# Score, mask and key transpose of the linear-attention chunk loop issued one chunk ahead

**Trace summary.** How to read it: one execution, slowest core, us unless ns; L and a number is a source line. 1 busy time by engine, 2 the same in 40 slices (tenths; PEclk the granted TensorE clock), 3 DMA queues, 4 the chain that set the end, 5 groups by cost and what they waited for, 6 DMA issues and landing times.

```text
span 3959.1 us, 41319 instructions; the slowest of 8 cores (3929.1 to 3959.1 us)
## 1 busy us (share of the span) xinstructions
PE 2437.1 (62%) x11964; PEld 1109.6 (28%) x11964; DVE 1556.6 (39%) x2699; ACT 1116.4 (28%) x2112; POOL 530.6 (13%) x497
## 2 busy tenths in 40 slices
PE   2554553654545333899983044678887592799983
PEld 1222221322222111344431022233333241344431
DVE  1332323333333233254443643275757232244543
ACT  2342433433424212412121012133334362312121
POOL 0010110000101000000012510032323130000013
PEclk9676775766756555999996556655656795899996
DMA  7001001010010235222224004100000345222213
GB/s 123 11 22 32 11 22 32 1 32 11 22 32 11 70 111 132 40 33 38 37 62 126 7 6 113 46 1 1 1 1 1 70 141 123 53 33 33 43 53 128
DMA packets 94184, 184.72 MB, mean 47 GB/s; under 512 B 18784, under 2 KB 53616, under 8 KB 93680
## 3 DMA queue, kind: packets, MB, share of 16 engines
q1 hardware_dynamic: 63312, 133.79, 11.1%
q0 software_dynamic: 30656, 48.29, 7.9%
HBM read 186.26 MB, written 44.07 MB: 58 GB/s over the span
## 4 chain that ended last, share of the span: by engine, by line
PE 49%; DMA 14%; ACT 10%; issue 10%; DVE 10%; POOL 6%; SPq 1%; DVEq 0%; ACTq 0%; POOLq 0%
PE psu_u L35 17%; PE psd_u L35 11%; PE b_u L35 9%; DMA xt_u<-xa_p 8%; POOL xo_u L35 4%; PE bq_u L35 3%; PE psZ_u L35 2%; ACT L35 2%; PE bE_u L35 2%; PE psU_u L35 2%; DVE ogb_u L35 1%; POOL bgB_u L35 1%; PE psY_u L35 1%; DVE ssum_u L35 1%; SPq L35 1%
## 5 line engine op out<-in xcount | busy, mean ns | idle before, releaser
L35 PE MATMUL psu_u<-hT_u,wu_u 128*128 128x512 bf16 (+1 forms) x2560 | 495.6, 355 | 66.5 <-ACT ar_u L35 66.5
L35 PE MATMUL psd_u<-wd_u,aT_u 128*128 128x512 bf16 (+1 forms) x2176 | 494.0, 386 | 33.6 <-DVE facc_u L35 33.3
L35 ACT ACTIVATE ar_u<-psu_u 128x512 bf16<-128x512 f32 (+1 forms) x320 | 164.8, 522 | 731.5 <-PE psu_u L35 696.0
L35 DVE TENSOR_TENSOR facc_u<-psd_u,facc_u 128x1024 f32<-128x1024 f32 (+1 forms) x238 | 291.2, 1223 | 115.8 <-PE psd_u L35 115.7
L35 PEld LDWEIGHTS psu_u<-hT_u,wu_u 128*128 128x128 bf16 x2560 | 225.9, 101 | 338.2 <-issue 115.0
L35 PE MATMUL b_u<-win_u,hT_u 128*64 128x512 bf16 x1056 | 266.9, 414 | 62.7 <-ACT sr_u L35 62.6
L35 PEld LDWEIGHTS psd_u<-wd_u,aT_u 128*128 128x128 bf16 (+1 forms) x2176 | 203.0, 99 | 314.3 <-issue 114.7
L35 DVE TENSOR_TENSOR aT_u<-ar_u 128x512 bf16<-128x512 bf16 (+1 forms) x320 | 120.7, 381 | 427.8 <-ACT ar_u L35 425.6
L35 PE MATMUL psu_u<-ufm_u,sel_u 128*128 128x256 bf16 x512 | 238.4, 628 | 9.5 <-DMA sel_u<-sel 9.5
L35 ACT ACT_TABLE_LOAD x134 | 171.9, 1283 | 227.4 <-PE b_u L35 74.6
L35 PE MATMUL b_u<-v_u,att_u 64*64 64x256 bf16 x132 | 48.4, 366 | 256.7 <-DVE att_u L35 256.7
(11 more groups left out here) (247 smaller groups left out, 3677.3 us busy)
## 6 DMA issues: line engine op xcount, KB each, us to landing
xt_u<-xa_p SPq DMA_DIRECT2D x96, 512.0 KB, 4.4
xa_p<-xo_u SPq DMA_DIRECT2D x48, 512.0 KB, 3.3
wu_u<-w_up POOLq DMA_DIRECT2D x32, 512.0 KB, 5.9
wd_u<-w_down POOLq DMA_DIRECT2D x16, 1024.0 KB, 8.0
xt_u<-xp SPq DMA_DIRECT2D x32, 256.0 KB, 6.3
xr_u<-xp SPq DMA_DIRECT2D x16, 512.0 KB, 6.6
S_u<-sg SPq DMA_DIRECT2D x8, 1024.0 KB, 9.9
glas<-Sn_u SPq DMA_DIRECT2D x8, 1024.0 KB, 4.4
```

The costliest lines, as they stand in the source:

```text
L35: return lambda e: getattr(e, method)(*a, **k)
```

**Timings so far.**

- time, median of 3 runs: 3942.74 us (3937.59 to 3949.27)
- the profiled execution's own time: 3960.62 us
- its span, slowest core: 3959.1 us (cores 3929.1 to 3959.1)
- PE busy: 2437.1 us, 62%
- DVE busy: 1556.6 us, 39%
- ACT busy: 1116.4 us, 28%
- POOL busy: 530.6 us, 13%
- 300 to 600 us (GLA): PE, DVE, ACT busy: 156.98, 94.00, 107.16 us; granted clock 0.69
- 600 to 900 us (GLA): PE, DVE, ACT busy: 152.10, 95.14, 107.98 us; granted clock 0.66

**Task.**

```python
att = jnp.where(mask, jnp.einsum('nbhtk,nbhsk->nbhts', q_in, k_in), 0.0)
o_intra = jnp.einsum('nbhts,nbhsv->nbhtv', att, v)
u = jnp.einsum('nbhsk,nbhsv->nbhkv', k * jnp.exp(b_last - bcum), v)
def step(h, inp):
    d, uu = inp
    return d[..., None] * h + uu, h
h_final, h_prev = lax.scan(step, h0.astype(jnp.float32), (decay, u))
o_inter = jnp.einsum('nbhtk,nbhkv->nbhtv', q * jnp.exp(bcum), h_prev)
```

**Change tried.** A new function `p1_stage(c)` issues score, transpose, mask and copy for all four heads of a chunk. It is called for chunk 0 ahead of the loop, and for chunk c+1 at the start of chunk c. `att` and `kds` get eight buffers in place of two; the score takes 256 columns of its bank and the transposed key 512, one part for each head.

```diff
--- before.py
+++ after.py
@@ -898,21 +898,32 @@
                 postnorm_res(env, psm[0:n, :], ["bv0/psv", "bv1/psv"], n, gpost, "gpost", xr_[0:n, :], "xr0", xo_[0:n, :], f"xo{k2}", eng2="pool")
                 store(dst_ap, xo_[0:n, :], f"xo{k2}", f"xo{k2}")
 
+            def p1_stage(c):
+                c0, c1 = c * 64, (c + 1) * 64
+                k = c % 2
+                for h in range(H):
+                    P.op("pe", I("matmul", psa[0:64, h * 64:(h + 1) * 64], lhsT=kin[:, h, c0:c1], rhs=qin[:, h, c0:c1], start=True, stop=True), reads=["kin", "qin"], writes=[f"bq0/psa{h}"])
+                    P.op("pe", I("transpose", out=psK[0:64, h * 128:(h + 1) * 128], in_=kdec[:, h, c0:c1], identity=idt[:, :]), reads=["kdec", "ident"], writes=[f"bq1/psK{h}"])
+                for h in range(H):
+                    P.op("dve", I("tensor_tensor", out=att[k * H + h][0:64, :], in0=psa[0:64, h * 64:(h + 1) * 64], in1=maskT[0:64, :], op=ALU.mult), reads=[f"bq0/psa{h}", "maskT"], writes=[f"att{k}_{h}"])
+                    P.op("act", I("copy", out=kds[k * H + h][0:64, :], in_=psK[0:64, h * 128:(h + 1) * 128]), reads=[f"bq1/psK{h}"], writes=[f"kds{k}_{h}"])
+
+            p1_stage(0)
             for c in range(nct):
                 c0, c1 = c * 64, (c + 1) * 64
+                if c + 1 < nct:
+                    p1_stage(c + 1)
                 for h in range(H):
-                    i2 = (c * H + h) % 2
+                    k = c % 2
+                    att_h, kds_h = att[k * H + h], kds[k * H + h]
+                    attn, kdsn = f"att{k}_{h}", f"kds{k}_{h}"
                     vh = vt[0:64, c, h * DV:(h + 1) * DV]
-                    P.op("pe", I("matmul", psa[0:64, 0:64], lhsT=kin[:, h, c0:c1], rhs=qin[:, h, c0:c1], start=True, stop=True), reads=["kin", "qin"], writes=["bq0/psa"])
-                    P.op("dve", I("tensor_tensor", out=att[i2][0:64, :], in0=psa[0:64, 0:64], in1=maskT[0:64, :], op=ALU.mult), reads=["bq0/psa", "maskT"], writes=[f"att{i2}"])
-                    P.op("pe", I("transpose", out=psK[0:64, 0:128], in_=kdec[:, h, c0:c1], identity=idt[:, :]), reads=["kdec", "ident"], writes=["bq1/psK"])
-                    P.op("act", I("copy", out=kds[i2][0:64, :], in_=psK[0:64, 0:128]), reads=["bq1/psK"], writes=[f"kds{i2}"])
                     if not sample:
-                        P.op("pe", [I("matmul", pso[0:64, h, :], lhsT=att[i2][0:64, :], rhs=vh, start=True, stop=False),
+                        P.op("pe", [I("matmul", pso[0:64, h, :], lhsT=att_h[0:64, :], rhs=vh, start=True, stop=False),
                                     I("matmul", pso[0:64, h, :], lhsT=qe[:, h, c0:c1], rhs=Sbf[:, h, :], start=False, stop=True)],
-                             reads=[f"att{i2}", "v", "qe", f"Sbf{h}"], writes=[f"bo{h // 2}/pso{h}"])
+                             reads=[attn, "v", "qe", f"Sbf{h}"], writes=[f"bo{h // 2}/pso{h}"])
                         pu = psu[h % 2]
-                        P.op("pe", I("matmul", pu[:, :], lhsT=kds[i2][0:64, :], rhs=vh, start=True, stop=True), reads=[f"kds{i2}", "v"], writes=[f"bu/psu{h % 2}"])
+                        P.op("pe", I("matmul", pu[:, :], lhsT=kds_h[0:64, :], rhs=vh, start=True, stop=True), reads=[kdsn, "v"], writes=[f"bu/psu{h % 2}"])
                         di = h * NCH + c
                         P.op("dve", I("scalar_tensor_tensor", out=S[:, h, :], in0=S[:, h, :], scalar=decay[:, di, 0:1], in1=pu[:, :], op0=ALU.mult, op1=ALU.add),
                              reads=[f"S{h}", "decay", f"bu/psu{h % 2}"], writes=[f"S{h}"])
@@ -926,10 +937,10 @@
                             load(S0[:, bs, :], f"S0_{hf}", T["sg"][bs, h, :, :].rearrange("b k v -> k b v"), sem=f"S0_{hf}")
                         P.op("dve", I("tensor_tensor", out=qeM[:, :, :], in0=colmask[:, :, :], in1=qe[:, h:h + 1, 0:64].broadcast_to([128, NB, 64]), op=ALU.mult),
                              reads=["qe", "colmask"], writes=["qeM"])
-                        P.op("dve", I("tensor_tensor", out=kdM[0:64, :, :], in0=kds[i2][0:64, :].rearrange("p (o k) -> p o k", o=1).broadcast_to([64, NB, 128]),
+                        P.op("dve", I("tensor_tensor", out=kdM[0:64, :, :], in0=kds_h[0:64, :].rearrange("p (o k) -> p o k", o=1).broadcast_to([64, NB, 128]),
                                       in1=rowmask[0:64, :].rearrange("p (b o) -> p b o", o=1).broadcast_to([64, NB, 128]), op=ALU.mult),
-                             reads=[f"kds{i2}", "rowmask"], writes=["kdM"])
-                        P.op("pe", I("matmul", pso[0:64, h, :], lhsT=att[i2][0:64, :], rhs=vh, start=True, stop=False), reads=[f"att{i2}", "v"], writes=[f"bo{h // 2}/pso{h}"])
+                             reads=[kdsn, "rowmask"], writes=["kdM"])
+                        P.op("pe", I("matmul", pso[0:64, h, :], lhsT=att_h[0:64, :], rhs=vh, start=True, stop=False), reads=[attn, "v"], writes=[f"bo{h // 2}/pso{h}"])
                         for hf in range(2):
                             bs = slice(hf * HB_, (hf + 1) * HB_)
                             P.op("act", I("copy", out=S0bf[:, bs, :], in_=S0[:, bs, :]), reads=[f"S0_{hf}"], writes=[f"S0bf_{hf}"])
@@ -986,7 +997,7 @@
                 bq1b = bq1.bitcast(BF16)
                 W["banks"] = {"psT": bq0b[:, 512:1024].rearrange("p (k t) -> p k t", k=8), "psTo": bA, "psq": [bq0[:, 0:256], bq1[:, 0:256]],
                               "psv": [b23[:, 0:512], b23[:, 512:1024]], "psm": b23, "psu": [bE[:, 0:256], bE[:, 256:512]],
-                              "psa": bq0[:, 0:64], "psK": bq1b[:, 0:128], "pso": b67}
+                              "psa": bq0[:, 0:256], "psK": bq1b[:, 0:512], "pso": b67}
                 m01p = sb("m01p", [128, 1024], F32)
                 load(m01p[:, :], "m01", T["m01p"])
                 maskTp = sb("maskTp", [64, 64], F32)
@@ -1012,8 +1023,8 @@
                     tl["v"] = sbx("v", [64, ntok // 64, D], BF16)
                     tl["sr"] = sbx("sr", [64, ntok // 64, D], BF16)
                     tl["decay"] = sbx("decay", [128, HNmax, 1], F32)
-                    tl["att"] = [sbx(f"att{i}", [64, 64], BF16) for i in range(2)]
-                    tl["kds"] = [sbx(f"kds{i}", [64, 128], BF16) for i in range(2)]
+                    tl["att"] = [sbx(f"att{i}", [64, 64], BF16) for i in range(2 * H)]
+                    tl["kds"] = [sbx(f"kds{i}", [64, 128], BF16) for i in range(2 * H)]
                     tl["sq"] = sbx("sq", [64, D], F32)
                     tl["ssum"] = sbx("ssum", [64, 3, H], F32)
                     tl["osb"] = sbx("osb", [64, D], F32)
```

**Forecast.** The prediction took a serial round trip between TensorE, VectorE and ScalarE in the prompt's chunk loop as the bound. Savings of 77 and 6 us less a 12 us charge gave net 71 us, so 3872 us, range 3848 to 3905.

**Outcome.** Faster: a run takes 1.7% less time than it did.

The kernel took 3875.55 us (median of 8 runs, 3868.65 to 3880.84). The ratio to the kernel before is 0.9827, with a 95% interval of 0.9814 to 0.984. On 3942.74 us that is 68 us less, 63 to 73. The forecast was 3872 us, 71 us less, with a range of 3848 to 3905. Every ratio in this document compares runs without a half of the chip slowed at a lower clock, and those of the experiments are against runs of the kernel before taken beside them, whose median was 3952.8 us; so the experiments are to be compared by their ratios.

The account below looks back on a forecast made before the run.

Parts of the forecast that it names:

- A serial round between engines, none of them full, sets the pace: Prompt's chunk loop: a serial round trip between TensorE, VectorE and ScalarE sets the pace, 1.92 us between heads' state updates.
- Heads 1.1 us apart afterwards: Rounds between heads after the change: matmul 0.39, update 0.48 and two handoffs about 0.2, in all 1.1 us a head.
- The two handoffs of a round: Between increment matmul and state update in each head's round: about 0.2 us for both handoffs.
- The four masks: Start of a chunk, after the gating: four masks in one go take 0.84 us before the first update.
- 4.6 us from the gating to the last update, and 3.2 us saved in chunks 1 to 3: Chunks 1 to 3 of each tile: 7.8 us becomes 4.6, saving 3.2 us, 24 times, 77 us.
- The further gain of the last chunk: Last chunk of each tile, with no masks to make: 0.8 us more saved, 8 times, 6 us.
- 1.5 us lost in each tile's first chunk, 12 us in all: First chunk of each tile: two batches before its first update, charged 1.5 us, 8 times, 12 us.
- The total, 71 us: Whole kernel: net saving of 71 us, to 3872 us; chance of faster 0.93.
- A lower granted clock under the denser matmuls: Projections between the small matmuls: lower clock costs more than rounds give back, then about 3965 us; chance of slower 0.03.

**Why the prediction was right.**

**The main cause.** The kernel went from 3942.74 to 3875.55 us because two pieces of independent work left the serial round between heads. Before, two loops of equal length tied each head to the one before it. One ran over VectorE: state update, then the mask of the next head in the same queue, then three matmuls, 1.92 us. The other ran over ScalarE: state update, cast of the state, then the copy of the next head's transposed key in the same queue, then the increment matmul, 1.91 us. The two met at the increment matmul at 495.55 us: mask and matmuls came down one way to it, the key copy, ended at 495.31, the other. Timeline of all engines, kernel before, 480 to 500 us:

```profile
...
494.53 0.21 DVE L35 TENSOR_TENSOR att_u<-bq_u,maskTp_u 64x64 bf16<-64x64 f32 x1
...
494.88 0.39 PE L35 MATMUL b_u<-v_u,att_u 64*64 64x256 bf16 x1 [0.56 <-DVE att_u L35]
495.06 0.25 ACT L35 COPY kds_u<-bq_u 64x128 bf16<-64x128 bf16 x1
...
```

The change takes mask and key copy out of both, and updates come 1.20 us apart. Neither half does it alone. With only score and mask issued ahead the round stayed at 1.91 us and the kernel gained 0.52% (3927.61 us) over runs of the kernel before taken beside it. With only transpose and key copy issued ahead the round stayed at 1.92 us and the kernel was 0.36% slower (3965.88 us). With both batched ahead of a chunk's heads, but in the same chunk, it took 3883.3 us, a ratio of 0.9817, against 0.9827 for the change. So the measured gain is that of taking both out of the round; issuing them one chunk ahead adds nothing that the timed runs can show. In the traces, one execution of each, it does bring something: with both batched in the same chunk the prompt's loop closed 14.2 us later than with the change, and the mean span of the cores was 4.9 us longer.

**A serial round between engines, none of them full, sets the pace: right.** The engines' busy times hardly moved, and the prompt's loop ended 80.4 us earlier in the mean of the cores. In the Trainium skill, "PSUM — Partial Sum Buffer", section "Engine vs sequencer instructions", the queues of ScalarE and VectorE are strict first-in, first-out. The trace agrees: before, the score of a chunk's first head was made at 482.75 us, and its mask ran at 490.68 us, behind 2.80 us of gating of the chunk before, which it has no need of.

**Heads 1.1 us apart afterwards: nearly right, 1.20 measured.** The two handoffs of a round were put at about 0.2 us together. They are 0.11 us from the increment matmul's end to the update (466.83 to 466.94) and 0.25 us from the update's end to the next increment matmul (467.42 to 467.67). So three rounds take 0.3 us a chunk more than was put. The four masks made up for it: 0.84 us was charged from four single masks of 0.21, and in a row they take 0.60.

**4.6 us from the gating to the last update, and 3.2 us saved in chunks 1 to 3: right.** It measured 4.53 us in chunk 1, against 7.7 before. The further gain of the last chunk, which has no masks to make, was put at 0.8 us and measured 0.5 (4.01 against 4.53). Over all tiles, in the mean of the cores, chunks 1 to 3 take 80.1 us less, where 83 was put (77 and 6).

**1.5 us lost in each tile's first chunk, 12 us in all: wrong.** The forecast charged it for the second batch, which must be made before the first update. From the first mask to the last update this chunk took 7.46 us before and 7.40 us after. The two batches do delay the first update, to 3.50 us behind the first mask where it was 1.65. But the three rounds that follow give that back: from the first update to the last start it is 3.42 us and was 5.33. The term counted the delay too long. With 0.2 us in its place (the first mask comes 3.61 us behind the last cast of `v`, and came 3.35) the sum would be 8 x (3.17 + 3.15 + 3.68 - 0.2) = 78 us, which fits the 80.4 us by which the prompt's loop ended earlier in the traces. That is worked out from one tile. Over all tiles and cores the same stretches sum to 271.8 us a core before and 193.2 us after, 78.6 less, and the first chunks take 1.5 us a core more in all, not 12.

**The total, 71 us against 68 (63 to 73): right, with some luck.** The forecast's sum and the timed gain agree, but the traces' own sum is 78 us: the overcharge of about 10 us on the first chunks met a gap of about the same size between traces and timed runs. The profiled execution of before was 18 us above the median of its runs, that of after 1.5 us, which is more than the difference. Where those 10 us sit was not located, so the mis-sized first chunk is hidden in the total.

**A lower granted clock under the denser matmuls, named as the strongest way to end slower: did not come.** On the slowest core the granted clock was 0.69 before and 0.69 after in 300 to 600 us; in 600 to 900 us it was 0.66 and is 0.70 (0.66 to 0.69 before and 0.69 to 0.70 after, over the eight cores). The mean over a core's whole span was 0.726 to 0.733 before and is 0.735 to 0.738. The denser matmuls did not cost clock, and no run isolates why it rose. How much of the gain is due to the slightly higher clock was not separated; the 78 us from VectorE's rows against the 80.4 us of the loop leave it about 2 us.

**What bounds the loop now.** The increments of neighbouring heads share one PSUM bank, and the kernel's recorder makes each wait for the other's update. So matmul (0.37 us), handoff (0.11), update (0.48) and handoff (0.25) stay in a row, about 1.2 us a head. Between 300 and 1200 us 121.3 us of TensorE's idle time end with a state update, but that is not the price of the shared bank: nearly all of it stands at the start of a chunk, while VectorE does the gating. The Trainium skill, "Perfetto Trace Analysis", section "Matmuls", advises that independent matmul groups rotate through different PSUM banks so that draining one overlaps the next. This loop doesn't do so, as the 0.25 us from each update's end to the next increment matmul show. That splitting the bank would help was not tried.

**What to carry to other kernels.**

When no engine is full, write down the loop from one iteration's update to the next through every engine's queue, and look for work in it that doesn't depend on the update but queues behind it. Look for a second loop of the same length before moving one thing: here each half alone gave 0.5% or a loss, and both together 1.7%. Batching that work ahead of the loop can be enough. Issuing it a whole iteration further ahead costs a double batch at the start (1.9 us a tile here), and the timed runs did not show that it brought anything.

**What the runs showed of the hardware that was not expected.**

Four masks of 64x64 in a row took 0.60 us together on VectorE, where one alone took 0.21 us. In the trace the four start 0.13 to 0.14 us apart and each lasts 0.21 us, so their rows overlap. Likewise four key copies in a row took 0.74 us on ScalarE: they start 0.15 to 0.16 us apart and last about 0.26 us each.

With the batch in the same chunk the heads were 1.31 us apart, and 1.20 us with the batch a chunk ahead, though the matmuls and the updates were of the same length. The 0.1 us lies between the update's end and the next increment matmul: 0.35 us (437.21 to 437.56) against 0.25 us. It goes with the number of engines whose semaphores the trace has this matmul wait for:

| the increment matmul waits for | kernel | matmuls, all cores | from the update's end to its start, median |
|---|---|---|---|
| VectorE | the change (second head of a tile's first chunk) | 64 | 0.15 us |
| VectorE and TensorE's own | the change (second to fourth heads else) | 704 | 0.25 us |
| VectorE, TensorE's own and ScalarE | batch in the same chunk (the same heads) | 704 | 0.36 us |

A row of the first kind, from the kernel after (all engines, 410 to 424 us), behind an update that ended at 420.35:

```profile
...
419.87 0.48 DVE L35 SCALAR_TENSOR_TENSOR S_u<-S_u,decay_u,bE_u 128x256 f32<-128x256 f32 x1 [0.27 <-PE bE_u L35]
...
420.50 0.27 PE L35 MATMUL bE_u<-v_u,kds_u 64*128 64x256 bf16 x1 [0.35 <-DVE S_u L35]
...
```

A row of the third kind, with the batch in the same chunk (all engines, 435 to 442.5 us), behind an update that ended at 437.21:

```profile
...
437.56 0.37 PE L35 MATMUL bE_u<-v_u,kds_u 64*128 64x256 bf16 x1 [0.25 <-PE b_u L35]
...
```

The waits other than the one for VectorE were met long before. So a further wait, though already satisfied, went with 0.1 us more each time. It is less clean in the 64 second heads of a tile's first chunk with the batch in the same chunk, which wait for VectorE and ScalarE: they spread from 0.25 to 0.41 us. No run changes the number of waits alone, so that the wait itself is the cause stays an inference. If it is, then of what the batch in the same chunk takes longer from the gating to the last update, about 8 us are the price of this wait and not of the missing look-ahead, as an estimate: nine rounds a tile, eight tiles, 0.11 us.
